# A two-layer hybrid trunk: the next half's first norm in another buffer, and spare engine time given to two streams in turn

## What was changed

Four things. The first norm of each half writes its squares and its scaled rows to the region `tm` instead of `y`, and the wait for the second copy to `h` moves from that norm into the stage `gdn`, ahead of its write to `y`. In `select` the first phase copies its second tile at step 1 instead of 8, and later phases at the end of step 8. In `weave` the two streams take turns at being first, an engine can save up three rounds' allowance instead of two, and TensorE's allowance beside the experts is 0.55 instead of 0.50. The assumed costs of VectorE's instructions change a little, and an instruction that waits for its own end is no longer charged 0.06 more. Marks are counted in one pass and kept for the other.

```diff
     def cost(self, n):
-        return {"pe": 0.0, "act": 0.22 + n / 1300.0, "dve": 0.07 + n / 900.0}[self.engine]
+        return {"pe": 0.0, "act": 0.22 + n / 1300.0, "dve": 0.13 + n / 960.0}[self.engine]
...
         c = self.inc(ins, name, n)
         self.own()
-        return c + 0.06
+        return c
...
-        if phase_free:
-            yield K.att.issued("act", ("h placed", 1), phase_free)
-            act.wait_ge(K.att.act_done, K.att.mark("act", ("h placed", 1), phase_free))
...
-def gdn(S, half, banks):
+def gdn(S, half, banks, before):
...
         v.also("gdn out")
+        if before:
+            yield K.att.issued("act", ("h placed", 1), before)
+            dve.wait_ge(K.att.act_done, K.att.mark("act", ("h placed", 1), before))
...
+        def place(c):
+            t = tile_of(c)
+            if t >= 2:
+                yield E.summed(TILE * (t - 1))
+                act.wait_ge(K.v_free, TILE * (t - 1))
+            yield a.inc(nc.scalar.activation(hb[:, t % 2, :], y[:, c, :], ACT.Copy), ("h placed", c), n=D)
+
         for n, (c, hd) in enumerate(STEPS):
-            t = tile_of(c)
-            if hd == 0:
-                if t >= 2:
-                    yield E.summed(TILE * (t - 1))
-                    act.wait_ge(K.v_free, TILE * (t - 1))
-                yield a.inc(nc.scalar.activation(hb[:, t % 2, :], y[:, c, :], ACT.Copy), ("h placed", c), n=D)
+            if n == 0 or n == 1 and tile_of(1) < 2:
+                yield from place(n)
...
+            if n == 8 and tile_of(1) >= 2:
+                yield from place(1)
...
-        yield norm_stage(S, "mix ", tiles, y, K.par("mix_g"), None, hT, wide, x_need, PHASES[n - 1] if n else None)
+        yield norm_stage(S, "mix ", tiles, K.region("tm", HT, D), K.par("mix_g"), None, hT, wide, x_need)
...
-        yield gdn(S, half, narrow)
+        yield gdn(S, half, narrow, PHASES[n - 1] if n else None)
...
 CREDIT_ALONE = 0.6
-CREDIT_BESIDE = {"pe": 0.50, "dve": 0.62, "act": 0.85}
+BURST = 3
+CREDIT_BESIDE = {"pe": 0.55, "dve": 0.62, "act": 0.85}
...
     while True:
+        turn += 1
...
-            pool[e] = min(pool[e] + more, 2 * more)
-            for S, _ in work:
+            pool[e] = min(pool[e] + more, BURST * more)
+            for S, _ in work[::1 if turn % 2 else -1]:
                 lane = lanes[S.name].get(e)
                 if lane is not None:
                     pool[e] = lane.run(pool[e])
```

More of the change, by code:

```diff
@@ L138, in __init__ @@
     def __init__(self, nc, dram, marks):
-        self.nc, self.dram, self.marks = nc, dram, marks
+        self.nc, self.dram, self.marks, self.counted = nc, dram, marks, {}
         self.arena = nc.alloc_sbuf_tensor("arena", [P, ARENA], f32)
@@ L247, in also @@
     def also(self, name):
-        self.S.K.marks[self.S.key(self.engine, name)] = self.S.count[self.engine]
+        self.S.K.counted[self.S.key(self.engine, name)] = self.S.count[self.engine]
     def own(self):
@@ L290, in refine, with norm_stage @@
     yield v.link(nc.vector.scalar_tensor_tensor(r, t, 1.5, r, ALU.add, ALU.mult), "refined")
-def norm_stage(S, tag, src, xn, gain, row, dst, banks, x_need, phase_free):
+def norm_stage(S, tag, src, xn, gain, row, dst, banks, x_need):
     K, nc = S.K, S.K.nc
@@ L2214, in mix_stages @@
         if half == 0:
-            yield norm_stage(S, "mem ", K.region("tm", 2, D), y, K.par("mem_g"), None, hT, wide, (K.load_near(("mem", l)), K.mem_in, 16 * (l + 1)), None)
+            yield norm_stage(S, "mem ", K.region("tm", 2, D), y, K.par("mem_g"), None, hT, wide, (K.load_near(("mem", l)), K.mem_in, 16 * (l + 1)))
             yield memory_keys(S)
-        yield norm_stage(S, "xat ", tiles, y, K.par("xattn_g"), None, hT, wide, None, None)
+        yield norm_stage(S, "xat ", tiles, y, K.par("xattn_g"), None, hT, wide, None)
         yield cross_attention(S, half)
-        yield norm_stage(S, "ffn ", tiles, y, None, K.par("ffn_row"), hT, wide, None, None)
+        yield norm_stage(S, "ffn ", tiles, y, None, K.par("ffn_row"), hT, wide, None)
         yield queries(S, wide)
@@ L2279, in weave @@
     sync = Lane(loads(K))
-    credit = {(S.name, e): 0.0 for S, _ in work for e in ENGINES}
     pool = dict.fromkeys(ENGINES, 0.0)
     half_slice = 0
-    idle = 0
+    idle = turn = 0
     while True:
+        turn += 1
         before = (sum(S.count[e] for S, _ in work for e in ENGINES), len(K.loaded), E.at, half_slice)
@@ L2353, in program @@
         weave(K)
+    return K.counted
 def layouts(a):
@@ L2389, in build @@
     dram["out"] = nc.dram_tensor("out_0", (1, T, D), f32, kind="ExternalOutput").ap()
-    program(nc, dram, marks, counting)
+    return program(nc, dram, marks, counting)
 def kernel(**inputs):
@@ L2396 @@
     arrays = layouts({n: np.ascontiguousarray(v) for n, v in inputs.items()})
-    marks = {}
-    build(bacc.Bacc("TRN2", target_bir_lowering=False, num_devices=1), arrays, marks, True)
-    learnt = dict(marks)
+    marks = build(bacc.Bacc("TRN2", target_bir_lowering=False, num_devices=1), arrays, {}, True)
     nc = bacc.Bacc("TRN2", target_bir_lowering=False, num_devices=1)
-    build(nc, arrays, marks, False)
-    assert marks == learnt
+    assert build(nc, arrays, marks, False) == marks
     r = run_bass_kernel_spmd(nc, [{"in_" + n: a for n, a in arrays.items()}], core_ids=[0])
```

## What the kernel has to compute

```python
for l in range(DEPTH):
    h = rms_norm(x, mix_norm[l])
    ... = jnp.split(h @ w_in[l], splits, axis=-1)
    y_a, y_b, y_c, y_d = ssd_mixer(...), gdn_mixer(...), gla_mixer(...), dsa_mixer(...)
    x = x + jnp.concatenate([y_a, y_b, y_c, y_d], axis=-1) @ w_out[l]
    x = x + memory_xattn(rms_norm(x, xattn_norm[l]), rms_norm(mem, mem_norm[l]), ...)
    x = x + peer_ffn(rms_norm(x, ffn_norm[l]), peer_w_query[l], peer_sub_keys[l], peer_u[l], peer_v[l])

def block(i):                                  # of peer_ffn
    s1, i1 = lax.top_k(s[..., 0, :], 16); s2, i2 = lax.top_k(s[..., 1, :], 16)
    top, pos = lax.top_k(cand, 16)             # cand: the 256 sums s1 + s2
    eidx = jnp.take_along_axis(cidx, pos, axis=-1)
    gate = jax.nn.softmax(top, axis=-1)
    act = jax.nn.gelu(jnp.einsum("bthkd,btd->bthk", u_tab[eidx], hb))
    return jnp.einsum("bthk,bthkd->btd", gate * act, v_tab[eidx])
```

## Baseline

| what | us |
|---|---|
| median of 3 runs (lowest, highest) | 4156.22 (4144.39, 4162.04) |
| the profiled execution's time, and its span | 4164.49, 4163.2 |
| busy: TensorE, VectorE, GpSimd, ScalarE | 3349.3, 2657.6, 2209.1, 1002.2 |
| second tile copied to `h` (line 1899), first three phases | 576.54, 1563.98, 2570.95 |
| squares of the next half's first norm (line 311) begin | 577.75, 1743.17, 2572.17 |

### Its profile

One profiled execution on the slowest core, in us unless ns is written; L12 is line 12 of the kernel. 1 busy time (PEld: TensorE's weight loads), 2 busy tenths in 40 slices (PEclk: granted clock), 3 DMA queues, 4 the chain that ended last, 5 costly groups with the idle time before them and its releaser, 6 DMA issues. The chain is left out here.

```text
span 4163.2 us, 38975 instructions
## 1 busy us (share of the span) xinstructions
PE 3349.3 (80%) x10776; PEld 1863.7 (45%) x10776; DVE 2657.6 (64%) x7298; ACT 1002.2 (24%) x3171; POOL 2209.1 (53%) x2052
## 2 busy tenths in 40 slices
PE   7657577899986787799986778789998587877877
PEld 6546333455464533345544643345555463322332
DVE  3451599677654299856576249967766518985554
ACT  2221122233321122222232112222233122222222
POOL 0000377777730077766770027777774006777776
PEclk9867788999986788999996888999999678899999
DMA  3002599999942199999991349999996127999999
GB/s 144 31 20 97 188 375 369 387 410 410 386 177 76 68 364 368 364 396 354 409 382 49 116 159 373 366 376 410 410 397 242 43 69 299 373 368 406 409 407 366
DMA packets 347960, 1188.05 MB, mean 285 GB/s; under 512 B 34528, under 2 KB 75488, under 8 KB 341984
## 3 DMA queue, kind: packets, MB, share of 16 engines
q0 software_dynamic: 294912, 1073.87, 66.9%
q1 hardware_dynamic: 52832, 111.67, 7.4%
HBM read 1183.30 MB, written 2.10 MB: 285 GB/s over the span
## 5 line engine op out<-in xcount | busy, mean ns | idle before, releaser
L2070 POOL DMA_INDIRECT arena<-in_peer_u,arena x1024 | 1080.2, 1055 | 1590.0 <-DVE arena L1924 1272.1
L2098 DVE SCALAR_TENSOR_TENSOR arena<-arena 128x1024 f32<-128x1024 f32 x1024 | 1254.1, 1225 | 571.4 <-DMA arena<-in_peer_u,arena 552.5
L2176 PE MATMUL ps<-arena 128*128 128x512 f32 x2048 | 1156.2, 647 | 323.3 <-ACT arena L2161 264.2
L2078 POOL DMA_INDIRECT arena<-in_peer_v,arena x1024 | 1128.7, 1102 | 348.3 <-issue 252.9
L2180 PE MATMUL ps<-arena 128*128 128x512 f32 x2048 | 1126.2, 632 | 0.0
L2176 PEld LDWEIGHTS ps<-arena 128*128 128x128 f32 x2048 | 378.0, 201 | 798.7 <-ACT arena L2161 461.8
L2180 PEld LDWEIGHTS ps<-arena 128*128 128x128 f32 x2048 | 401.4, 202 | 378.1 <-issue 361.4
L2161 ACT ACTIVATE arena<-arena 128x128 f32<-128x128 f32 x1024 | 384.3, 391 | 374.5 <-DVE arena L2128 338.5
L2151 ACT ACTIVATE arena<-arena 128x4 f32<-128x4 f32 x256 | 52.8, 206 | 1158.1 <-DVE arena L2122 1158.1
L402 PE MATMUL ps<-arena 128*128 128x256 f32 x896 | 245.5, 383 | 1.8 <-DVE arena L431 1.0
L402 PEld LDWEIGHTS ps<-arena 128*128 128x128 f32 x896 | 170.6, 192 | 146.8 <-issue 135.8
(11 more groups left out here) (355 smaller groups left out, 3618.7 us busy)
## 6 DMA issues: line engine op xcount, KB each, us to landing
arena<-in_w_in SPq DMA_DIRECT2D x36, 1024.0 KB, 8.0
arena<-in_w_out SPq DMA_DIRECT2D x16, 1024.0 KB, 7.8
arena<-in_peer_wq SPq DMA_DIRECT2D x16, 1024.0 KB, 5.2
arena<-in_peer_u,arena POOLq DMA_INDIRECT x1024, 6.9
arena<-in_peer_v,arena POOLq DMA_INDIRECT x1024, 7.0
arena<-in_w_in SPq DMA_DIRECT2D x8, 848.0 KB, 6.5
arena<-in_w_in SPq DMA_DIRECT2D x4, 1120.0 KB, 8.1
arena<-in_w_in SPq DMA_DIRECT2D x4, 1040.0 KB, 8.0
```

The lines of the kernel that those rows point to most:

```text
L2070: pool.indirect_dma_start(u[:, g % RING_U, :], None, K.dram["peer_u"], bass.IndirectOffsetOnAxis(idx[:, (g // TILE) % 2, g % TILE:g % TILE ...
L2078: pool.indirect_dma_start(v[:, g % RING_V, :], None, K.dram["peer_v"], bass.IndirectOffsetOnAxis(idx[:, (g // TILE) % 2, g % TILE:g % TILE ...
L2098: nc.vector.scalar_tensor_tensor(u[:, s % RING_U, :], u[:, s % RING_U, :], 1.0, hb[:, (s // TILE) % 2, :], ALU.mult, ALU.mult, accum_out=d ...
L2176: nc.tensor.matmul(K.ps[:, 0, :], diag[:, g % RING_DIAG, :], v[:, g % RING_V, 0:512], start=(g % TILE == 0), stop=(g % TILE == TILE - 1), ...
```

## A guess before measuring

The prediction took the next half's late, slow chain to set each cycle's end. About 140 us of gap less 20 for slower gathers leaves about 120 a cycle, 360 over three: 4156 - 360, about 3795 us, range 3640 to 3950.

## Measured

The kernel now needs 6.8% less time.

The changed kernel takes 3871.84 us (3870.72 to 3881.94), against 4159.13 us for the kernel before in the same comparison: a ratio of 0.932, interval 0.9292 to 0.9349. The profiled executions are 3881.94 and 4164.49 us, with spans of 3880.7 and 4163.2 us.

What follows compares the result with a forecast made beforehand.

Steps and rivals of the forecast that it cites:

- the gaps between the expert phases set the time: Behind the first cycle's gathers, 266 us pass at DMA share 0.18 while the next half finishes its mixers alone.
- the next half starts too late: Beside the experts: first scaling at 752.3, projection 764 to 1080; the change should end the projection about 280 us earlier.
- selection blocks it, and not the buffer: Early expert phase: selection, always served first, holds VectorE until about 737; the next half's first scaling follows at 752.3.
- selection could give time away: In the expert phase one selection step takes about 18 us, while its 16 gathers take about 44 us.
- a head start is worth half of itself: Work behind the projection runs at half pace beside the experts: 280 us there replace about 140 us of gap.
- gathers get slower by 20 us a cycle: Expert phases: 20 us a cycle lost, since TensorE is already busy 417 of 440 us behind the selection.
- The start and the last phase: The kernel's start and its last expert phase were claimed to stay as they are.
- The case for a slower kernel: Waiting mixer instructions stretch a gather pair from 2.75 to 4 us, costing 320 us a cycle; about 4300 us; slower: 0.05.

## Afterwards

### Why the prediction was right, and which of its terms were off

**The main cause.** The gain comes from letting the two streams, the mixers' and the one with attention and selection, take turns at being served first. What this frees is VectorE. The changed kernel without the turns took 4164.5 us, a ratio of 1.0005 (0.9988 to 1.0021) to the kernel before; the kernel before with the turns alone took 3933.8 us (0.9458), against 4160.8 us without them in the same comparison: 227 of the 289 us that the whole change takes off. The other buffer adds about 57 us on top of the turns (3929.2 us with the norm put back in `y`), and nothing without them. The new allowances and costs add nothing that can be measured (3863.0 us with the old ones). Lengths of phases and gaps below are those of one profiled execution of each kernel.

**That the gaps between the expert phases set the time, and that the next half starts too late: right.** Before, 275 us passed in each cycle from the last dot product of an expert phase to the first of the next, with hardly a gather, while the next half finished alone; after, 145 to 164 us do. The first scaling of the next half, the step of its norm that VectorE does, went from 752 to 472 us in the first cycle.

**That selection blocks it, and not the buffer: right.** In the changed kernel without the turns the squares of the norm were done at 466 us, freed by the buffer, and the scaling on VectorE still came at 770 us, right behind selection's last rows at 769 us. In the third cycle the squares were done at 2501 us and the scaling came at 2763. Shortening a wait on ScalarE did not matter while the following step stood behind another stream on VectorE.

**That selection could give time away: right.** With the turns its last rows came at 843 us instead of 751, and GpSimd had no long wait for rows inside a phase.

**That a head start is worth half of itself, so that the gap loses 140 us: too much, by two errors that partly cancel.** The work between the projection's end and the output projection was to go half as fast beside the experts as alone. It went slower than that. Before, in the first cycle, the projection's last record is at 1099 us and the output projection's stage begins at 1313: 82 us up to the last dot product and 132 alone. After, the same work takes 712 to 1228, 509 us beside the experts and 7 alone. If one us beside the experts is worth r of one alone, 82 r + 132 = 509 r + 7, so r = 0.29; the third cycle gives 0.32 and the second 0.43. On the other hand, the projection gave more than was counted: its own matmuls (line 399, before the change 402) ran 212 us (481 to 693) instead of 316 (764 to 1080). Most of this came from attention, which had begun at 817 us in the middle of the projection and now began at 847, behind it. With the whole change but the old allowances, attention also began behind the projection, and these matmuls ran 237 us (475 to 711); with the new allowances but no turns it began within it, and they ran 308 us (780 to 1087). What left the projection went to the stretch behind it, where attention now ran beside the mixers (847 to 1211). So r is a pace beside the experts and attention together; the two shares were not separated. Together the gaps lost 122, 129 and 112 us instead of 140.

**Why more head start gave less.** In the first cycle the turns alone moved the scaling from 752 to 580 us and shortened the cycle from 973 to 894 us; the whole change moved it another 108 us, and the cycle only went to 884. The gap did lose another 36 us (189 to 153). Of the 153 us, 138 lie behind the first matmul of the output projection, as many as in the kernel before. But the phase became longer, from 705 to 731 us. That went with the new allowances and costs, not with the early start. With the whole change but the old ones the scaling came at 468, the phase took 703 us, the gap 161 and the cycle 864. With the new ones but no turns the scaling came at 770, and the phase took 725 us all the same. Attention ran longer too (847 to 1211 us, 767 to 1064 with the turns alone), but it was not what the output projection waited for in the end. Attention's last result, the mixers' last step, and the start of the output projection in the changed kernel (of the first two lines the last start counts, of the third the first):

```profile
L637 DVE TENSOR_TENSOR arena<-ps,arena x2: 420/422/425, 1059.2 to 1210.2; 128x256 f32<-128x256 f32 x2
...
L996 DVE TENSOR_TENSOR arena<-arena x2: 694/695/696, 1020.8 to 1227.0; 128x512 f32<-128x512 f32 x2
...
L1538 PE MATMUL ps<-arena x16: 272/422/445, 1228.0 to 1231.1; 128*128 128x128 f32 x16
```

The mixers were the later of the two by 17 us. How much of VectorE's time attention took from them was not separated.

**That gathers get slower by 20 us a cycle: right in size by luck, not in its cause.** The first three phases grew by 33, 13 and 14 us. The prediction blamed a full TensorE. With the old allowances and costs in the changed kernel they grew by 5, 5 and 6 us, so most of the growth belongs to numbers that were not in that term. The trace shows GpSimd with no time left: from 715 to 1000 us of the changed kernel its 194 gather instructions were busy 223.6 us, and its waits in that stretch, all but 5.8 us of them for its own issue, fill the rest of the 285 us:

```profile
POOL arena L2076 <- issue: 29.0, 95, 0.3
POOL arena L2084 <- issue: 26.9, 84, 1.6
POOL arena L2084 <- PE ps L2186: 5.2, 13, 1.0
POOL arena L2076 <- DVE arena L1962: 0.3, 1, 0.3
POOL arena L2076 <- DVE arena L628: 0.3, 1, 0.3
```

So the length of a gather sets the pace there. GpSimd was busy 2209.1 us before and 2285.5 us after with the same gathers; the 76 us between them are near the 74 us by which the four phases grew. Not every one of them counts: with the old allowances GpSimd was busy 2258.2 us, 49 more than before, and the phases grew by 20. What makes a gather longer, an instruction of VectorE that it starts beside, is in the last section. How the new allowances bring more gathers into that place was not separated.

**What was left out: 21 us.** The start and the last phase were taken as unchanged; they grew by 7 and 14 us. The forecast was 360 us saved (3 x 120), and the profiled spans differ by 282; the 78 us between them are 57 us of gaps (3 x 140 - 363) and these 21; the three phases' loss matched (60 against 3 x 20).

**The case for a slower kernel did not come.** Mixer instructions waiting in order were to hold a pair of gathers up to 4 us. In the stretch from 715 to 1000 us, with both engines over 84% busy, 97 dot products took 285 us, 2.9 us each.

### What to carry to other kernels

Where two streams share an engine whose order is fixed at build time, look at which of them is served first, and whether that one needs its speed: here the favoured one was far ahead of its only consumer, and the other set the end of the cycle. Removing a wait pays only if the next step can go, so follow the freed instruction to the next engine before counting the gain. And price a head start by the pace that it gets beside the other work (0.29 to 0.43 here, not one half). When several numbers change at once, look at the stretches one by one: the new allowances shortened the gaps and lengthened the phases, and the time of the whole kernel showed neither.

### What the runs showed of the hardware that was not expected

A gather that GpSimd issues can be held up by one instruction of VectorE, and the busy share of VectorE tells only part of it. Windows of the last phase before, and of the changed kernel (busy: PE, PEld, DVE, ACT, POOL; then PEclk, DMA share, GB/s):

```profile
3740.00:4140.00 400.00, 307.91 (x615) 115.00 (x613) 205.03 (x460) 83.72 (x304) 305.56 (x310) 0.94 1.02 406
```

```profile
715.00:1000.00 285.00, 247.96 (x831) 124.30 (x830) 240.43 (x627) 87.13 (x269) 223.62 (x194) 0.96 0.97 356
1000.00:1221.00 221.00, 193.48 (x607) 84.03 (x606) 180.42 (x396) 68.77 (x224) 175.61 (x149) 0.95 0.96 353
```

With VectorE 51% busy one gather instruction takes GpSimd 0.99 us (305.56 / 310) and 406 GB/s move; with VectorE 82 to 84% busy it takes 1.15 and 1.18 us, and about 355 GB/s move. GpSimd is as full in the fast stretch: its waits there, all but 15.2 us of 94.4 for its own issue, fill the 400 us too. The transfers themselves land sooner in the slower stretch (median 6.2 us, against 7.9 us in the fast one), so fewer of them were under way. The DMA share alone, 0.97, would not have told it. But the share of VectorE does not order the stretches: in the kernel before, from 484 to 750 us, it was 95% busy and a gather took 1.11 us (208.10 / 187).

The trace shows it gather by gather. Two gathers of the changed kernel, each with the dot product beside it (start and length in us):

```profile
808.98 0.95 POOL L2076 DMA_INDIRECT arena<-in_peer_u,arena  x1 [0.30 <-issue]
809.05 1.22 DVE L2104 SCALAR_TENSOR_TENSOR arena<-arena 128x1024 f32<-128x1024 f32 x1
...
823.94 1.23 DVE L2104 SCALAR_TENSOR_TENSOR arena<-arena 128x1024 f32<-128x1024 f32 x1 [1.03 <-DMA arena<-in_peer_u,arena]
824.07 1.91 POOL L2084 DMA_INDIRECT arena<-in_peer_v,arena  x1 [0.30 <-issue]
```

The first starts 0.07 us ahead of its dot product and takes 0.95 us. The second starts 0.13 us into one, and ends at 825.98, 0.81 us behind the end of that dot product (825.17). It is so throughout. Of the 2048 gathers of the changed kernel, 555 start at least 0.06 us into a dot product that has at least 0.25 us to go, and nine tenths of these end 0.80 to 0.82 us behind it. The 370 that start with VectorE idle take 0.93 to 0.98 us. Other instructions with two operands in `arena` (`TENSOR_TENSOR`, `SCALAR_TENSOR_TENSOR`) hold a gather like a dot product does: of 68 gathers the median ends 0.81 us behind them. `MAX8`, `FIND_INDEX8`, `MATCH_REPLACE8` and `TENSOR_REDUCE` do not: the 65 that start as deep in one of these take 0.93 to 0.95 us. So the two engines get in each other's way through the experts' own dot products first of all. In the kernel before 460 gathers start that deep in one.

The Trainium skill, page SBUF — State Buffer, section Who interferes with whom, says that VectorE and GpSimd share a pair of ports, and that beside a VectorE instruction in a two-port mode whichever of the two engines comes second is blocked for the whole instruction. The trace agrees with a block to the end of the instruction (0.81 us from there to the end of the gather), and with the first to come not being held (0.95 us for the gather at 808.98). The instructions that hold most gathers here are told by their two operands, though, and no run shows in which mode they ran.
